# Paged stick-breaking attention: each page of keys and values laid on 32 partitions in runs of 8 KB

**Profile.** The page is one execution under the profiler, slowest core; times in us unless marked ns, Lnnn a source line. Parts: engine busy times, 40 slices in busy tenths (PEclk is TensorE's granted clock), DMA queues, the critical chain, the costliest instruction groups (busy, mean ns, idle before and its releaser), DMA issues. The chain is left out here.

```text
span 3293.9 us, 53126 instructions
## 1 busy us (share of the span) xinstructions
PE 2930.1 (89%) x17678; PEld 2110.7 (64%) x17678; DVE 1593.6 (48%) x2731; ACT 1387.9 (42%) x2618; POOL 674.0 (20%) x1216
## 2 busy tenths in 40 slices
PE   8999979999899999998999948788788864699998
PEld 5888758888555555555888835455455532488887
DVE  2000043222688888886666634434333424666663
ACT  4122132222577777776656513323333313333332
POOL 0000012212122222220312243433433300000000
PEclk9999989999899999999999979989898977899999
DMA  5444454444301010103322279999999976433221
GB/s 184 160 165 153 160 167 164 161 165 162 109 1 39 1 39 1 42 7 91 104 76 55 62 254 373 386 384 380 377 386 383 358 283 238 149 112 107 102 82 40
DMA packets 271541, 548.79 MB, mean 167 GB/s; under 512 B 42401, under 2 KB 111617, under 8 KB 268226
## 3 DMA queue, kind: packets, MB, share of 16 engines
q1 hardware_dynamic: 221602, 331.74, 29.4%
q0 software_dynamic: 49696, 214.02, 18.1%
HBM read 485.95 MB, written 126.68 MB: 186 GB/s over the span
## 5 line engine op out<-in xcount | busy, mean ns | idle before, releaser
L418 PE MATMUL proj_ps_G<-proj_w_hi,proj_xT_hi 128*128 128x512 f32 x1024 | 402.1, 393 | 4.0 <-DVE proj_xT_lo L290 4.0
L422 PE MATMUL proj_ps_G<-proj_w_hi,proj_xT_lo 128*128 128x512 f32 x1024 | 399.4, 390 | 0.0
L420 PE MATMUL proj_ps_G<-proj_w_lo,proj_xT_hi 128*128 128x512 f32 x1024 | 399.1, 390 | 0.0
L1616 PE MATMUL sbs_ps_T<-held,sbs_k_ring 128*128 128x128 f32 x2048 | 295.8, 306 | 106.7 <-DMA sbs_k_ring<-in_cache_k_sb 92.9
L1454 DVE COPY sbs_kT<-sbs_ps_T 128x512 f32<-128x512 f32 x256 | 176.3, 689 | 420.7 <-PE sbs_ps_T L1616 420.6
L1378 POOL DMA_DIRECT2D sbs_v_ring<-in_cache_v_sb x512 | 276.0, 539 | 441.2 <-issue 440.4
L1616 PEld LDWEIGHTS sbs_ps_T<-held,sbs_k_ring 128*128 128x128 f32 x2048 | 264.6, 160 | 148.6 <-DMA sbs_k_ring<-in_cache_k_sb 102.4
L362 ACT ACTIVATE proj_out<-proj_ps_G,proj_stat 128x512 f32<-128x512 f32 (+1 forms) x136 | 93.3, 688 | 567.4 <-PE proj_ps_G L422 562.7
L290 DVE TENSOR_TENSOR proj_xT_lo<-proj_ps_T,proj_xT_hi 128x512 fp32r<-128x512 f32 (+1 forms) x68 | 42.2, 663 | 508.3 <-ACT proj_xT_hi L352 508.3
L626 POOL CAST sbp_sp_hi<-sbp_sp 128x512 fp32r<-128x512 f32 (+3 forms) x320 | 171.9, 551 | 507.5 <-DVE sbp_sp L668 507.5
L668 DVE SCALAR_TENSOR_TENSOR sbp_sp<-sbp_Z,sbp_el 128x512 f32<-128x512 f32 (+3 forms) x320 | 180.0, 603 | 119.9 <-ACT sbp_el L746 119.6
(11 more groups left out here) (287 smaller groups left out, 5741.4 us busy)
## 6 DMA issues: line engine op xcount, KB each, us to landing
sbs_k_ring<-in_cache_k_sb SPq DMA_DIRECT2D x512, 256.0 KB, 10.1
sbs_v_ring<-in_cache_v_sb POOLq DMA_DIRECT2D x512, 256.0 KB, 6.1
out_k_win_s<-in_cache_k_win POOLq DMA_DIRECT2D x16, 2044.0 KB, 8.3
out_v_win_s<-in_cache_v_win POOLq DMA_DIRECT2D x16, 2044.0 KB, 8.1
proj_out<-in_w_in SPq DMA_DIRECT2D x32, 512.0 KB, 5.2
proj_x_in<-in_x_prompt SPq DMA_DIRECT2D x32, 512.0 KB, 3.7
dls_k_in<-in_cache_k_win SPq DMA_DIRECT2D x16, 1024.0 KB, 10.7
dls_v_in<-in_cache_v_win SPq DMA_DIRECT2D x16, 1024.0 KB, 14.5
```

The source lines that it names most:

```text
L418: nc.tensor.matmul(ps_G[0:n, g, :], xT_hi[:, slot, k, 0:n], w_hi[:, k, cols], start=(k == 0), stop=False)
L420: nc.tensor.matmul(ps_G[0:n, g, :], xT_hi[:, slot, k, 0:n], w_lo[:, k, cols], start=False, stop=False)
L422: mm = nc.tensor.matmul(ps_G[0:n, g, :], xT_lo[:, slot, k, 0:n], w_hi[:, k, cols], start=False, stop=(k == KC - 1))
L1616: tr = nc.tensor.transpose(ps_T[:, x % TB, pr * P:(pr + 1) * P], k_ring[:, q % RING, i, pr * P:(pr + 1) * P], ident[:, :])
```

**Timings so far.**

- median of three runs: 3298.59 us
- the profiled execution's own time: 3295.42 us
- its span in the trace: 3293.9 us
- busy: TensorE, VectorE, ScalarE: 2930.1, 1593.6, 1387.9 us
- mean DMA rate over the span: 167 GB/s
- keys of the pages: 512 transfers of 256 KB, 10.1 us from issue to landing (median)
- values of the pages: 512 transfers of 256 KB, 6.1 us

**Reference program.**

```python
k_past = cache_k_sb[i][page_table].reshape(dec_b, past, N_HEADS_SB, HEAD_DIM)
v_past = cache_v_sb[i][page_table].reshape(dec_b, past, N_HEADS_SB, HEAD_DIM)
...
def _stick_breaking(q, k, v, q_pos, k_pos, bias):
    z = jnp.einsum('bqhd,bkhd->bhqk', q, k).astype(jnp.float32) / math.sqrt(HEAD_DIM)
    z = z + bias.astype(jnp.float32)[None, :, None, None]
    mask = (k_pos[None, :] < q_pos[:, None])[None, None]
    log_1m = jnp.where(mask, jax.nn.log_sigmoid(-z), 0.0)
    rest = lax.cumsum(log_1m, axis=3, reverse=True) - log_1m
    a = jnp.where(mask, jnp.exp(jax.nn.log_sigmoid(z) + rest), 0.0)
    return jnp.einsum('bhqk,bkhd->bqhd', a.astype(v.dtype), v)
```

**Change tried.** A page is loaded onto 32 partitions, with four successive positions (8 KB) on each, so that the four pages of a group stand side by side on the 128 partitions. Slice g of a ring group then holds every fourth position of the group. The copies out of the transposes therefore write kT with a step of four elements, and the weights are read with a step of four before they are transposed; the scores, the scan and the products with the values keep their order and shapes. The queues, the rings and the waits are as they were.

```diff
+    LANES = PAGE // GP
...
+        def by_lane(keys):
+            return keys.rearrange("p a (n g) -> p a g n", g=GP)
...
-                        eng.dma_start(ring[:, q % RING, i, :], cache[bass.ds(page, 1), :, :].rearrange("a s c -> (a s) c")) \
+                        eng.dma_start(ring[LANES * i:LANES * (i + 1), q % RING, :, :].rearrange("p g c -> p (g c)"),
+                                      cache[bass.ds(page, 1), :, :].rearrange("a (s g) c -> (a s) (g c)", g=GP)) \
                             .then_inc(loaded[q % RING], 16)
...
-                nc.vector.tensor_copy(kT[:, j, :, i * PAGE:(i + 1) * PAGE],
+                nc.vector.tensor_copy(by_lane(kT[:, j, :, :])[:, :, i, :],
                                       ps_T[:, x % TB, :].rearrange("p (a n) -> p a n", a=PAIRS)).then_inc(kT_odd, 1)
...
-                nc.scalar.activation(kT[:, j, :, i * PAGE:(i + 1) * PAGE],
+                nc.scalar.activation(by_lane(kT[:, j, :, :])[:, :, i, :],
                                      ps_T[:, x % TB, :].rearrange("p (a n) -> p a n", a=PAIRS), ACT.Copy).then_inc(kT_even, 1)
...
-                    tr = nc.tensor.transpose(AT[:, i * P:(i + 1) * P], a[:, i * PAGE:(i + 1) * PAGE], ident[:, :])
+                    tr = nc.tensor.transpose(AT[:, i * P:(i + 1) * P], a[:, :].rearrange("p (n g) -> p g n", g=GP)[:, i, :], ident[:, :])
```

**Effect.** New time over old: 1.1178, so slower.

The changed kernel took 3694.29 us (median of four runs, 3673.48 to 3732.43) against 3299.31 us before (3297.12 to 3306.03): a ratio of 1.1178, 95% interval 1.1143 to 1.1212. It is slower by about 395 us. The profiled execution, 3732.43 us, was a slow one, 1.6% above the fastest of the four and left out of the ratio, so the stretches of its trace are some 38 us long beside the median.

The account below looks back on a forecast made before the run. The prediction took key and value transfers in the paged stick-breaking stage to bind, TensorE close behind. Faster streams save 54 us, slower weight transposes return 12, net about 40 less: 3258 us, range 3228 to 3395.

Parts of the forecast that it names:

- The transfers bind the stage, with TensorE close behind: Paged stick-breaking stage, some 700 us: key and value transfers bind at 378 GB/s; TensorE, busy 565 of 703 us, follows.
- Runs of 8 KB let the streams go faster: Paged stick-breaking stage: 8 KB runs raise key and value streams to the next stage's 409 GB/s, 649 us instead of 703.
- The copies with a step of four are small: Key copies in the paged stage writing every fourth element (VectorE 176.3 us, ScalarE 147.1), mostly waiting for TensorE, add little.
- The weight transposes with a step of four: Weight transposes reading every fourth element (23.2 us) in the paged stage; half as slow again would give back 12 us.
- The rival: Paged stage loads: keys and values meeting on the same 32 partitions bind; 78 us per tenth lost, 3377 us; slower 0.43.

Follow-up runs that it names:

- run 49: Not a label: the text reads "a run 49 us faster". That run is the changed kernel with page i on partitions i, i+4, i+8 and so on: 3251.89 us.

**Why the forecast was wrong.**

The forecast was 3258 us, 40 us faster, with 3228 to 3395 as its range; the kernel took 3694 us. The main cause: a page that lands on 32 partitions of one half of the 128 slows both streams from 378 to 234 GB/s, in a stage that the streams bind. The 265.6 MB of the stage take 703 us at the one rate and 1135 at the other, 432 us more; in the profiled execution, 38 us above the median, the stage grew by 434 us. It is shown by one edit: with the same 8 KB runs, copies and reads, but the page on every fourth partition of all 128, the kernel took 3251.89 us. With runs of 2 KB on the 32 partitions it took 3750.72 us.

- *The transfers bind the stage, with TensorE close behind.* Right. TensorE's waits for key loads were 92.9 us before and 416.9 after, and the DMA share was about 1.0 both times. A share of 1.0 says that the engines are occupied, not that bytes go fast: at 1.04 they moved 385 GB/s and at 1.03 256.
- *Runs of 8 KB let the streams go faster, up to the rate of the next stage, for 54 us less.* The mechanism was right, but it needs the spread that the next stage had. The next stage lands its runs on all 128 partitions, and the forecast took its 409 GB/s for loads on 32 of them, which ran at 234. This is the step that failed. With each page spread over the whole 128 the 8 KB runs gave 403 GB/s and a run 49 us faster than the kernel before (3251.89 against 3300.86); that run pairs positions in another order than the reference.
- *The copies with a step of four are small.* Wrong in size and right for the time. The forecast put nothing for them, as if they kept their 689 ns (VectorE) and 592 ns (ScalarE); they take about 1.09 and 1.11 us. With the loads of before and the copies and reads with the step alone the kernel took 3302.8 us, a ratio of 1.0002 (0.9985 to 1.0018), since VectorE and ScalarE had waited for TensorE (420.7 and 134.7 us). They count only once the streams are faster: with the spread 8 KB runs TensorE waits more for ScalarE (37.7 us) than for the key loads (28.2).
- *The weight transposes with a step of four could be half as slow again, 12 us.* Not so: they took 318 ns before, 337 with the copies and reads with the step alone and 322 with the spread runs.
- *The rival: a page lands on a quarter of the partitions, and where keys and values stand at the same quarter the landing side binds, 78 us for each tenth of the rate.* The landing side did bind, and the price was mis-sized. The rate fell by 38% (234 instead of 378), not by a tenth. By the forecast's own sum, 703 us times 378/234, that is some 433 us instead of 78. The chance of 0.43 for slower stood beside a range that ended at 3395 us, little beyond one tenth. The condition was not the right one either. It is not the quarter: 32 partitions spread over all 128 ran at 406 GB/s, 32 spread over one half at 238. And the two queues need not meet: at the end of the changed kernel's stage, with the values nearly alone for 12 us, 8 KB of them took 566 ns, against 382 with the spread runs. Alternating halves is no cure: with successive pages on alternate halves the kernel took 3650.65 us.

What the half means is bounded by three placements of 32 partitions: side by side (234 GB/s over the stage), every second one of a half (238 from 2000 to 2600 us), every fourth one of all (406 there). No run placed a page on a whole half, or measured one queue alone for a whole stage. The Trainium skill (SBUF — State Buffer, The DMA port swizzle) says that partitions 0 to 31 and 0 to 63 alike reach 8 of 16 ports, and gives about 218 GB/s for them; the slow placements here ran at 216 to 261 GB/s in the stretches shown, all but one above the page's figure, so the traces agree with it only to that degree. The forecast's rival named this section without its figure. Priced by it, 265.6 MB at 218 GB/s are 1218 us, an estimate from the page, where the trace has 1143.

**What to carry to other kernels.**

Where a stage is bound by loads, read which partitions each transfer reaches before counting the length of its runs: transfers that each stay in one half of the partitions gave 234 to 261 GB/s over most of the stage here, and the same runs over a step of four gave 406. A rate taken from another stage is worth its number only for the same placement. And a slower copy under a stream that sets the pace costs nothing until that stream is mended; then it is the next wait.

**What the runs showed of the hardware.**

- Long runs did pay: with 8 KB runs on every fourth of all 128 partitions the two queues together held 414 GB/s between 2000 and 2200 us, against 385 with 2 KB runs in the kernel before.
- Two queues on opposite halves of the partitions did not add up. In the first 50 us of the changed kernel the keys were 2.3 pages ahead and so, if pages land in order, mostly on the half opposite to the values: 239 GB/s. With the values' pages moved by half the partitions, which brings both mostly onto the same half, it was 216. The cause is open.
- Writing the transposed keys with a step of four elements took VectorE 1092 ns for 128x512 float32 instead of 689, and ScalarE 1111 instead of 592, with the same loads; reading the weights with that step as the operand of a transpose left the transpose at 337 ns against 318.
- TensorE's mean granted clock was lower where it waited longer for keys: 0.90 over the stage before (92.9 us of waiting), 0.73 in the change (416.9 us), and 0.95 with the spread runs (28.2 us).
